# Decoder layer on eight cores: the feed-forward's transposed input read by transposing DMAs instead of transposed on TensorE

## The diff under test

The transposes of `h1b` on TensorE, their copies out of PSUM and the store of the transposed block are gone. The bf16 row tile is stored as rows beside the float32 one. `h1T` of 512 tokens is now read by 16 transposing DMAs on the SP queue, each from 512 rows and 128 columns in HBM to 128 partitions x 512 elements, each with its own semaphore.

```diff
-    h1T_d = nc.dram_tensor("h1T_scr", [4, 128, 8192], BF16, kind="Internal")
+    h1b_d = nc.dram_tensor("h1b_scr", [2048, D], BF16, kind="Internal")
...
-    def ln1_tail(p, t, banks):
+    def ln1_tail(p, t):
 
         hb = h1b[t % 2]
+        r0 = (4 * p + t) * 128
 
         def cast():
-            store(h1_d[(4 * p + t) * 128:(4 * p + t + 1) * 128, :], full(rows[t], 2048), ("h1", t), w=[("dh1", 4 * p + t)])
+            store(h1_d[r0:r0 + 128, :], full(rows[t], 2048), ("h1", t), w=[("dh1", 4 * p + t)])
             acopy(full(hb, 2048), full(rows[t], 2048))
-
-        def tr():
-            b0, b1 = (nb8(), nb8()) if p == 3 else banks
-            for c in range(16):
-                b = b0 if c < 8 else b1
-                transpose(V(psb, b * 1024 + (c % 8) * 128, [[1, 128]]), V(hb, c * 128, [[1, 128]]))
-            acopy(V(h1Ts[0], t * 128, [[512, 8], [1, 128]]), V(psb, b0 * 1024, [[128, 8], [1, 128]]))
-            dcopy(V(h1Ts[1], t * 128, [[512, 8], [1, 128]]), V(psb, b1 * 1024, [[128, 8], [1, 128]]))
-            if t == 3:
-                for h in range(2):
-                    store(h1T_d[p, :, h * 4096:(h + 1) * 4096], full(h1Ts[h], 4096), ("h1Ts", h), w=[("dh1T", p, h)])
-        return cast, tr
+            store(h1b_d[r0:r0 + 128, :], full(hb, 2048), ("h1b", t % 2), w=[("dh1b", 4 * p + t)])
+        return cast
...
     def h1T_load(b_):
         for th in range(2):
-            load("sp", V(h1T, th * 8192, [[1, 8192]]), h1T_d[2 * b_ + th, :, :], ("h1T", th), r=[("dh1T", 2 * b_ + th, 0), ("dh1T", 2 * b_ + th, 1)])
+            k = 2 * b_ + th
+            for c in range(16):
+                out = V(h1T, th * 8192 + c * 512, [[1, 512]])
+                src = DAP(h1b_d, k * 512 * D + c * 128, [[D, 512], [1, 128]])
+                pr.add("sp", lambda e, out=out, src=src: e.dma_start_transpose(out=out.ap, in_=src), r=[("dh1b", 4 * k + i) for i in range(4)], w=[out], dma=("h1T", th, c))
...
             bg.setdefault(2 * t + 2, []).append(cast)
-            bg.setdefault(2 * t + 4, []).append(tr)
```

More of the change, by code:

```diff
@@ L234, in build @@
     xpT = at_(qT).sb("xpT", 2048, F32)
-    h1Ts = [at_(xpA).sb("h1Ts0", 8 * 512, BF16), Region(addr[id(mT)][0] + 8192, total).sb("h1Ts1", 8 * 512, BF16)]
     s_lo = A.o
@@ L826, in build @@
         for t in range(4):
-            cast, tr = ln1_tail(p, t, ((0, 1), (2, 3))[t % 2])
+            cast = ln1_tail(p, t)
             bg.setdefault(2 * t, []).append(ln_apply(rows[t], ln1_o[t], lngb, 0))
```

## What the kernel has to compute

```python
proj = h @ w_in[l]                                   # (B, S, IN_WIDTH)
q, k, v, c_gate, b_gate, u = jnp.split(proj, SPLITS, axis=-1)
...
attn = _sliding_window_attention(q, k, v, sinks[l])  # (B, S, ATTN_WIDTH)
conv = _short_gated_conv(c_gate, b_gate, u, conv_w[l])
mixed = jnp.concatenate([_rms_norm(attn, g_attn[l]), _rms_norm(conv, g_conv[l])], axis=-1)
mix_out = mixed @ w_out[l]
h = _layer_norm(DEEPNORM_ALPHA * h + mix_out, ln1_g[l], ln1_b[l])
ffn = (jax.nn.silu(h @ w_gate[l]) * (h @ w_up[l])) @ w_down[l]
h = _layer_norm(DEEPNORM_ALPHA * h + ffn, ln2_g[l], ln2_b[l])
```

## Baseline

| what | before |
|---|---|
| median of 2 runs | 2696.33 us |
| the profiled execution's own time | 2698.22 us |
| span of the profiled core | 2697.2 us |
| TensorE (PE) busy | 2627.3 us, 97% |
| VectorE, ScalarE busy | 715.9 us, 497.8 us |
| chain that ended last | PE 94%, DMA 3% |
| DMA queue of GpSimd (q0) | 256.39 MB, 55.3% of 16 engines' span |
| DMA queue of SP (q1) | 88.82 MB, 9.4% |

### Profiler output for the unedited kernel

One profiled execution on the slowest core, in us unless ns is written; L12 is line 12 of the kernel. 1 busy time (PEld: TensorE's weight loads), 2 busy tenths in 40 slices (PEclk: granted clock), 3 DMA queues, 4 the chain that ended last, 5 costly groups with the idle time before them and its releaser, 6 DMA issues.

```text
span 2697.2 us, 33473 instructions; the slowest of 8 cores (2688.8 to 2697.2 us)
## 1 busy us (share of the span) xinstructions
PE 2627.3 (97%) x13026; PEld 1213.8 (45%) x13266; DVE 715.9 (27%) x1454; ACT 497.8 (18%) x922; POOL 99.5 (4%) x191
## 2 busy tenths in 40 slices
PE   6899999999999999999999999999999999999998
PEld 2444444444444444444444444444444444444443
DVE  2454554554552311111110111124210111011126
ACT  1333433433432200000000001122100000000021
POOL 1010010010000000000000000000000000000000
PEclk9999999999999999999999999999999999999999
DMA  9999999999999694333553425457733354434352
GB/s 165 200 171 185 204 189 186 202 186 191 202 186 210 167 240 74 71 67 66 97 91 63 87 57 131 85 110 207 184 63 65 69 102 77 80 68 79 62 105 110
DMA packets 46619, 347.36 MB, mean 129 GB/s; under 512 B 4864, under 2 KB 4992, under 8 KB 19072
## 3 DMA queue, kind: packets, MB, share of 16 engines
q0 software_dynamic: 26928, 256.39, 55.3%
q1 hardware_dynamic: 19536, 88.82, 9.4%
HBM read 559.62 MB, written 41.94 MB: 223 GB/s over the span
## 4 chain that ended last, share of the span: by engine, by line
PE 94%; DMA 3%; issue 1%; DVE 1%; ACT 0%; POOL 0%; another core or an unknown queue 0%; DVEq 0%; ACTq 0%; POOLq 0%
PE ps L316 93%; DMA w<-w_qkv 3%; PE ps L320 1%; DVE rowsf L357 0%; DVE atok L342 0%; DVE y L357 0%; ACT pT L336 0%; ACT y L336 0%; DVE zc L342 0%; DVE small L622 0%; DVE small L342 0%; ACT usb L339 0%; POOL xT L366 0%; DVE h1Ts L360 0%
## 5 line engine op out<-in xcount | busy, mean ns | idle before, releaser
L316 PE MATMUL ps<-h1T,w 128*128 128x512 bf16 x5519 | 1212.1, 379 | 10.1 <-DMA h1T<-h1T_scr 4.2
L316 PEld LDWEIGHTS ps<-h1T,w 128*128 128x128 bf16 x5632 | 551.1, 98 | 669.2 <-issue 7.0
L316 PE MATMUL ps<-w,actT 128*128 128x512 bf16 x2586 | 568.6, 379 | 2.8
L316 PEld LDWEIGHTS ps<-w,actT 128*128 128x128 bf16 x2640 | 258.3, 98 | 311.5
L342 DVE TENSOR_TENSOR actT<-ps,sg 128x512 bf16<-128x512 f32 x176 | 121.8, 692 | 1032.2 <-PE ps L316 1015.0
L336 ACT ACTIVATE sg<-ps 128x512 f32<-128x512 f32 x176 | 105.2, 598 | 1325.2 <-PE ps L316 1325.1
L316 PE MATMUL ps<-xT,w 128*128 128x512 bf16 x1536 | 345.2, 381 | 1.5
L316 PEld LDWEIGHTS ps<-xT,w 128*128 128x128 bf16 x1536 | 147.8, 98 | 181.8 <-issue 14.6
L316 PE MATMUL ps<-w,mT 128*128 128x512 bf16 x1004 | 221.3, 379 | 1.1
L357 DVE SCALAR_TENSOR_TENSOR rowsf<-rowsf,ps 128x512 f32<-128x512 f32 x128 | 88.0, 688 | 468.1 <-PE ps L316 464.7
L316 PE MATMUL ps<-w,xT 128*128 128x512 bf16 x747 | 171.8, 383 | 23.9 <-DMA w<-w_qkv 22.8
(11 more groups left out here) (102 smaller groups left out, 847.4 us busy)
## 6 DMA issues: line engine op xcount, KB each, us to landing
w<-w_gu POOLq DMA_DIRECT2D x44, 2048.0 KB, 15.3
w<-w_cbu POOLq DMA_DIRECT2D x32, 1536.0 KB, 28.3
w<-w_down POOLq DMA_DIRECT2D x30, 1408.0 KB, 11.1
w<-w_out POOLq DMA_DIRECT2D x32, 1024.0 KB, 21.0
w<-w_qkv POOLq DMA_DIRECT2D x18, 1024.0 KB, 38.0
h_scr<-rows SPq DMA_DIRECT2D x16, 1024.0 KB, 21.6
rowsf<-h_scr SPq DMA_DIRECT2D x16, 1024.0 KB, 23.0
xT<-xT_c POOLq DMA_DIRECT2D x16, 512.0 KB, 32.0
```

The source lines that it names most:

```text
L316: pr.add("pe", lambda e: e.matmul(out.ap, lhsT=lhsT.ap, rhs=rhs.ap, start=start, stop=stop), r=[lhsT, rhs], w=[out])
```

## Expected

The prediction took TensorE to bound the kernel almost everywhere (busy 97% of the span). Its terms, -12 + 4 + 20 = +12 us, gave about 2708 us, 8 in 10 between 2682 and 2785 us.

## Measured

Slower: a run takes 2.6% more time than it did.

The change made the kernel slower: ratio 1.0264, interval 1.0252 to 1.0277, about 2767 us against 2696 us.

What follows compares the result with a forecast made beforehand.

Steps and rivals of the forecast that it cites:

- -12 us for work taken off TensorE: Projections and feed-forward: removing 256 transposes, about 17 us of TensorE time, was counted as a gain of 12 us in all.
- +4 us for ScalarE waiting on its buffers: Row casts: ScalarE stalls until a bf16 buffer's store to HBM has landed, priced at 4 us.
- +20 us for the first transposed load: Start of the feed-forward: the first load of h1T, now by transposing loads, lands later, a delay priced at 20 us.
- transposing loads of 5 us each: Slow tail: the first h1T load then needs 160 us, about 95 us beyond its cover, and the second outgrows its own.
- most of it hides behind the other banks: Projections: most of ScalarE's stall for its buffers was to hide behind the other PSUM banks, leaving 4 us.
- a landing after 21.6 us: Row stores land after 21.6 us, while a buffer is cast into again two tiles later, some 15 us on.
- the twelve batches of transposes in the passes: Projections of the second to fourth pass: 12.7 us of transposes, 8 counted as gain because late weights may eat part.
- the four in the feed-forward: Four transpose batches in the feed-forward, where TensorE is the only limit: 4.2 us surely won.
- The delay that the feed-forward's first block would have from it: First feed-forward matmuls: the last transposing load lands at 861 to 877 us instead of 863, plus contention; priced at 20 us.
- a guess of 2 to 2.5 us for each of 32 loads: First h1T load: each transposing load takes 2 to 2.5 us on its queue, 64 to 80 us after 797 us.
- The second block's load: Second load of h1T: has the 149 us of the down-projection over it and should hide.

## Looking back

### Why the prediction was wrong

The forecast was +12 us, from -12 us for work taken off TensorE, +4 us for ScalarE waiting on its buffers, and +20 us for the first transposed load. Measured were +71 us, ratio 1.0264 (1.0252 to 1.0277). The time lies inside the stated range of 2682 to 2785 us, but that range reached so high for transposing loads of 5 us each, which is not what filled it.

**The main cause is the store of the bf16 rows, not the transposing load.** Putting these stores alone on the kernel before, with its transposes and its plain loads untouched, took 2748.32 us against 2695.69 us, ratio 1.0195 (1.0175 to 1.0215): about 53 of the 71 us. Before, a row buffer was free as soon as TensorE had transposed it; with the change it is free when its store has landed. The cast into it stands in ScalarE's program in front of the copies that empty PSUM for the projections, so one late landing stops ScalarE (81.9 us in six waits), then VectorE, then TensorE (53.4 us in six).

**The step that failed is the price of that wait: ScalarE was to stand still for its buffers at a cost of 4 us, because "most of it hides behind the other banks".** The mechanism was named, but TensorE waited 53.4 us, more than ten times the price. The forecast's own numbers, a landing after 21.6 us and a buffer wanted after some 15 us, gave 6.6 us for each wait; that these hide was assumed, and nothing showed it. Three things were missed. The landing time was a median over stores of a stream without the new ones; in the second pass the two stores that mattered landed after 27.2 and 34.7 us, and ScalarE wanted their buffers 11.4 and 23.2 us after the issue. The wait comes twice in each of three passes. And the clock is granted lower after the idle stretches: 15 recorded matmuls took 5.12 us at a granted clock of 0.78 where 16 had taken 3.62 us. Over the whole kernel the matmuls of the projections and of `h1T` and the transposes of the query rows took some 16 to 18 us longer for the same work (171.8 to 179.8, 345.2 to 348.1, 1212.1 to 1217.0 and 10.2 to 12.2 us), at a granted clock of 0.96 in the last three passes and 0.67 in the first 34 us of the feed-forward, where it had been 1.00 and 0.95. So up to a quarter of the loss is, as an estimate from these rows, time at the lower clock that came with the waits, a cost for which the forecast had no term.

**Why the landings are late: the queue, not only the two buffers.** With four buffers the cast no longer waited, and only 20 us came back (2747.89 us): the exponentials of the attention then waited 38.6 us for the float32 stores, the second of which landed after 35.2 us in the second pass, where before the change it had taken 24.1 us. With the order of each pair of stores exchanged the waits of ScalarE fell only from 81.9 to 73.6 us (2761.32 us). With the four bf16 stores behind all four float32 stores and buffers of their own, ScalarE waited for no store, and the feed-forward began at 860.1 us instead of 906.0 us; but the loads behind them on the queue were late in turn, and the time was 2740.35 us, 34 us above the kernel before on that chip. So, with buffers to spare, the place of the bf16 stores among the float32 ones decided whether ScalarE stood still; why the queue was late in the later passes even so is open. In the 60 us from 240 us on the DMA engines are busy all the time (share 1.01), mostly with the weights that GpSimd's queue loads. That agrees with what the Trainium skill says in "DMA: Bandwidth & Descriptors", section "Issuing engines are not separate DMA queues": transfers issued from different engines run on the same 16 DMA engines and interleave.

**The gain on TensorE came only where nothing else could end the wait.** The prediction counted 8 us for the twelve batches of transposes in the passes and 4.2 us for the four in the feed-forward. With the wait ended by a landing, the twelve bought nothing: the kernel that kept all its transposes and had the row stores besides started its feed-forward at 906.4 us, the changed one at 906.0 us. The four came through at 3.5 us: with four buffers and plain loads of the same bytes, the transposition left out, the feed-forward took 1835.7 us on every core, where the six cores that waited for no load before took 1839.1 to 1839.5 us.

**The transposing load was priced about right, in part by luck.** The delay that the feed-forward's first block would have from it was put at 20 us. With the change the stretch from the feed-forward's start to the end grew by 16.3 us on the profiled core although 3.5 us of transposes had left it, so some 20 us; and with four buffers, plain instead of transposing loads were 24 us faster; the plain loads of before had themselves made the profiled core wait 4.2 us, so some 20 of these are over the waits of before. The working was a guess of 2 to 2.5 us for each of 32 loads, which no row had shown. They took 83.2 us to issue, 2.6 us on average, but as one issue of 31.2 us and 31 of 1.7 us on average. The second block's load hid behind the down-projection, as forecast.

So the parts are 53 us before the feed-forward and 16 us in it. Some 3.6 us of the 53 are already there on the profiled core when the second pass begins (its first matmuls stand at 243.27 us instead of 239.71), before any row store. Much of that is the spread of the cores, 239.65 to 243.09 us before and 240.64 to 244.55 us with the change; the means differ by 2.2 us, and what makes them differ is left open.

### What to carry to other kernels

When a buffer's reader changes from an engine to a store, its release moves from the end of an instruction to a landing: price it with the landing of a store that has the new traffic ahead of it, on a queue whose DMA engines are as full as they will be, and count how often the buffer comes round. Then look at what stands behind the waiting instruction in the same engine's program; there a wait of an idle engine becomes one of the engine that bounds the kernel. More buffers alone may only hand the lateness to the next user of the queue.

### What the runs showed of the hardware that was not expected

The second block's 32 transposing loads of 128 KB each took 63.89 us to issue on the SP queue: 2.0 us on average, 1.16 us in the median, 10.6 us for the longest. For all 32 that is 4.19 MB in 63.89 us, 66 GB/s; before the change two plain loads of the same bytes there landed 13.5 us after their issue. The Trainium skill gives 261 GB/s as the effective bandwidth of transposing DMAs with a non-contiguous middle dimension, measured on one kernel ("DMA: Bandwidth & Descriptors", section "Latency and other measured facts"); the loads of this case, 66 GB/s beside weight loads, are far below it. And one issue can stand for long: in the first block one of the 32 took 31.2 us, while weights were loading and a plain load of 1 MB, issued just ahead of the transposing ones on the same queue, took 36.0 us to land. Which of the two held it was not tried.
